# Feature-major projections: from 512 features and three products to halves of 256 features and two products

## The diff under test

29 of the 33 feature-major blocks, those of `PAIRED`, are computed in another order. A block is done as two halves of 256 features, each over all of x, with four pieces each; the host arranges the weights of these blocks to suit. The high and the low part of x now lie in one tile, and a weight's high part is multiplied with both in one matmul of 512 columns, which fills a whole bank: one half of the bank for x's high part, one for the low part. The weight's low part is multiplied with x's high part as before, 256 columns, and added to the first half of the bank. So there are two matmuls where there were three, with 768 columns in all as before. VectorE adds the two halves of each bank with a reduction and then multiplies by the token scales in a further instruction; it waits for a block twice, after each half.

```diff
--- before.py
+++ after.py
@@ -45,6 +45,10 @@
     COL_AT[_k] = (_n, _w)
     _n += _w
 COL_N = _n
+
+
+PAIRED = {"ev_in": (1, 2, 3, 4, 5, 15, 6, 7, 8, 9, 10), "od_in": (1,), "ab_in": (10, 12, 9, 11, 13, 0, 1, 2, 3),
+          "nsa_in": (4, 5, 6, 8, 0, 1, 2, 3)}
 
 M_G = [0, 384, 768]
 M_C = 1152
@@ -191,8 +195,8 @@
         self.hi = [sb(f"whi{i}", [128, HALF], F32R)[:, :] for i in range(NSPLIT)]
         self.lo = [sb(f"wlo{i}", [128, HALF], F32R)[:, :] for i in range(NSPLIT)]
         self.x = sb("xres", [128, 2, D])
-        self.xhi = sb("xhi", [128, 16, 256], F32R)
-        self.xlo = sb("xlo", [128, 16, 256], F32R)
+        self.xx = sb("xx", [128, 2, 16, 256], F32R)
+        self.xhi, self.xlo = self.xx[:, 0, :, :], self.xx[:, 1, :, :]
         self.cst = sb("cst", [128, whole(C_N)])
         self.col = sb("col", [128, whole(COL_N)])
         self.st = sb("st", [128, 768])
@@ -1623,6 +1627,31 @@
             t = self.e.scalar_tensor_tensor(out=o, in0=halves(b.t), scalar=scale, in1=r, op0=MUL, op1=MUL)
         t.then_inc(*self.up("scaled", tag, nb, q, frees=[b]))
 
+    def pair_block(self, outs, tag, nb, scale=None, *events):
+
+
+        for q in range(2):
+            self.proj(2)
+            for event in events:
+                self.wait_ge(*event)
+            self.evict_pair(outs[q], tag, nb, q, scale)
+
+    def evict_pair(self, out, tag, nb, q, scale=None):
+        m, e = self.m, self.e
+        o = out if len(out.shape) == 3 else halves(out)
+        self.wait_ge("acc", tag, nb, q)
+        for f in range(2):
+            b = self.bank("acc", tag, nb, q, f)
+            e.tensor_reduce(o[:, f, :], b.t.rearrange("p (a n) -> p n a", a=2), AX.X, ADD).then_inc(
+                *self.up("summed", tag, nb, q, f, frees=[b]))
+        self.wait_ge("summed", tag, nb, q, 1)
+        r = bc(m.rb[:, :].unsqueeze(1), [128, 2, 256])
+        if scale is None:
+            t = e.tensor_tensor(o, o, r, MUL)
+        else:
+            t = e.scalar_tensor_tensor(out=o, in0=o, scalar=scale, in1=r, op0=MUL, op1=MUL)
+        t.then_inc(*self.up("scaled", tag, nb, q))
+
     def evict_small(self, out, tag, n):
         self.wait_ge("acc", tag, 0)
         b = self.bank("acc", tag, 0, 0)
@@ -1791,14 +1820,17 @@
         self.bg(self.entry_first())
         e.memset(m.l1_xa[:, :, 0:3], 0.0).then_inc(*self.up("l1_zero"))
         self.proj(4)
-        self.proj(2)
+        self.proj(1)
         self.entered()
         self.finish()
-        for nb in range(3):
-            for q in range(2):
-                k = nb * 4 + q * 2
-                self.evict(m.l1_xa[:, k:k + 2, 3:259], "l1_xa", nb, q)
-            self.proj((2, 4, 0)[nb])
+        xa = lambda nb, q: m.l1_xa[:, nb * 4 + q * 2:nb * 4 + q * 2 + 2, 3:259]
+        for q in range(2):
+            self.evict(xa(0, q), "l1_xa", 0, q)
+        self.proj(1)
+        self.evict_pair(xa(1, 0), "l1_xa", 1, 0)
+        self.proj(2)
+        self.evict_pair(xa(1, 1), "l1_xa", 1, 1)
+        self.pair_block([xa(2, 0), xa(2, 1)], "l1_xa", 2)
         self.wait_ge("const_in")
         lam = m.c("ev_lam", 0, 12)
         c8, s1, s2 = m.cell(12, "lam_c8"), m.cell(12, "lam_s1"), m.cell(12, "lam_s2")
@@ -1818,13 +1850,14 @@
         self.finish()
         for tag, dst, scale in (("l1_q", m.l1_r, SQ), ("l1_k", m.l1_i, None)):
             for nb in range(3):
-                if (tag, nb) == ("l1_k", 2):
-                    self.bg(self.lru_to_lhs())
+                k = nb * 4
+                if (tag, nb) != ("l1_k", 2):
+                    self.pair_block([dst[:, k:k + 2, :], dst[:, k + 2:k + 4, :]], tag, nb, scale, ("l1_y", 2))
+                    continue
+                self.bg(self.lru_to_lhs())
                 self.proj(4)
                 for q in range(2):
-                    k = nb * 4 + q * 2
-                    self.wait_ge("l1_y", 2)
-                    self.evict(dst[:, k:k + 2, :], tag, nb, q, scale)
+                    self.evict(dst[:, k + 2 * q:k + 2 * q + 2, :], tag, nb, q, scale)
         self.finish()
         self.bg(self.attention1(), R1[2])
         self.out_part("ev_out", 0, [0, 1, 2])
@@ -1836,10 +1869,7 @@
 
     def silu_blocks(self, n, dst, tag):
         for nb in range(n):
-            self.proj(4)
-            for q in range(2):
-                k = nb * 4 + q * 2
-                self.evict(dst[:, k:k + 2, :], tag, nb, q)
+            self.pair_block([dst[:, nb * 4 + q * 2:nb * 4 + q * 2 + 2, :] for q in range(2)], tag, nb)
             for q in range(2):
                 k = nb * 4 + q * 2
                 d = dst[:, k:k + 2, :]
...
@@ -2129,16 +2158,18 @@
         e.tensor_scalar(oml, lb, -1.0, 1.0, MUL, ADD).then_inc(*self.up("lb", 4))
         for H in range(2):
             for part in range(3):
-                self.proj(4)
+                z = [m.l3_z[:, part * 4 + q * 2:part * 4 + q * 2 + 2, 3:259] for q in range(2)]
                 if H == 0 and part == 0:
+                    self.proj(4)
                     self.entered()
                     self.wait_all("l2")
                     e.memset(m.l3_z[:, :, 0:3], 0.0).then_inc(*self.up("l3_zero"))
-                for q in range(2):
-                    k = part * 4 + q * 2
-                    if H:
-                        self.wait_ge("conv", 0, part, 3, 3)
-                    self.evict(m.l3_z[:, k:k + 2, 3:259], "l3_z", 3 * H + part, q)
+                    for q in range(2):
+                        self.evict(z[q], "l3_z", 0, q)
+                elif H == 0:
+                    self.pair_block(z, "l3_z", part)
+                else:
+                    self.pair_block(z, "l3_z", 3 + part, None, ("conv", 0, part, 3, 3))
                 if H == 0:
                     self.bg(self.conv(0, (part,)))
             self.proj(4)
@@ -2158,15 +2189,15 @@
                     self.step()
                 self.rate = R3[2]
             for i in range(3):
-                self.proj(4)
-                while g == 0 and ("z", i) not in self.f:
-                    self.step()
-                if i < 2:
-                    if g == 0:
-                        self.wait_ge("conv", 1, i, 3, 3)
-                    for q in range(2):
+                for q in range(2):
+                    self.proj(2)
+                    while g == 0 and ("z", i) not in self.f:
+                        self.step()
+                    if i < 2:
+                        if g == 0:
+                            self.wait_ge("conv", 1, i, 3, 3)
                         dst = (m.l3_q, m.l3_f)[i][g]
-                        self.evict(dst[:, q * 512:(q + 1) * 512], ("l3_q", "l3_f")[i], g, q)
+                        self.evict_pair(dst[:, q * 512:(q + 1) * 512], ("l3_q", "l3_f")[i], g, q)
                 if (g, i) == (0, 0):
                     self.rate = R3[1]
             if g == 0:
...
@@ -2389,10 +2420,7 @@
         self.finish()
         self.bg(self.attention4(), R4[0])
         for i in range(4):
-            self.proj(4)
-            for q in range(2):
-                k = i * 4 + 2 * q
-                self.evict(m.l4_q[:, k:k + 2, :], "l4_q", i, q, SQ)
+            self.pair_block([m.l4_q[:, i * 4 + 2 * q:i * 4 + 2 * q + 2, :] for q in range(2)], "l4_q", i, SQ)
             self.f.add(("q", i))
         self.rate = R4[1]
         for n in range(4):
...
@@ -2644,11 +2672,36 @@
                             self.mm(out, h[:, o:o + 128], xhi[:, k, :], start=first and f % 2 == 0, stop=False)
                             self.mm(out, h[:, o:o + 128], xlo[:, k, :], start=False, stop=False)
                             t = self.mm(out, l[:, o:o + 128], xhi[:, k, :], start=False, stop=last)
-                t.then_inc(*self.done("used", p, also=("acc", *tag) if last else None))
+                t.then_inc(*self.done("used", p, also=[("acc", *tag)] if last else ()))
                 self.tick()
         if tail:
             self.two_tiles(name, [(tag, tiles[i], 4 * i, i == 0, i == n - 1) for i in range(n - tail, n)],
                            lambda k, tt: ready(k), lhs)
+
+    def block(self, tag, name, i, mode, ready, head=None):
+        if i in PAIRED[name]:
+            self.project_pair(tag, name, i, ready)
+        else:
+            self.project(tag, name, range(i * 4, i * 4 + 4), mode, ready, head=head)
+
+    def project_pair(self, tag, name, block, ready):
+
+
+        m = self.m
+        for half in range(2):
+            b = [self.take("acc", "acc", *tag, half, f) for f in range(2)]
+            for i in range(4):
+                p, h, l = self.expect(name, 4 * block + 2 * half + i // 2, i % 2 * HALF)
+                for j in range(4):
+                    k = 4 * i + j
+                    self.wait_ge(*ready(k))
+                    for f in range(2):
+                        o = j * 256 + f * 128
+                        self.mm(halves(b[f].t), h[:, o:o + 128], m.xx[:, :, k, :], start=k == 0, stop=False)
```

(57 more changed lines are left out.)

## What the kernel has to compute

```python
def even_layer(x, norm, w_in, conv_w, conv_b, w_a, b_a, w_i, b_i, lam, w_out):
    h = rms_norm(x, norm)
    z = h @ w_in
    xa, ga, q, k, v, gb = jnp.split(z, split_points(EVEN_SIZES), axis=-1)
    ya = rg_lru(causal_conv(xa, conv_w, conv_b), w_a, b_a, w_i, b_i, lam) * jax.nn.silu(ga)
    yb = dilated_attention(q, k, v) * jax.nn.silu(gb)
    return jnp.concatenate([ya.astype(x.dtype), yb.astype(x.dtype)], axis=-1) @ w_out
...
def odd_layer(x, norm, w_in, w_alpha, b_alpha, head_norm, v_norm, w_s, b_s, w_out):
    h = rms_norm(x, norm)
    z = h @ w_in
...
def _even_mixer(u, w_in, lb, conv_w, a_log, dt_bias, hgrn_g, gdn_g, w_out):
    z = (u @ w_in).astype(jnp.float32)
...
def _nsa_mixer(u, w_in, cmp_pos, cmp_w1, cmp_w2, w_out):
    z = (u @ w_in).astype(jnp.float32)
...
def _swiglu(u, w_gu, w_down):
    gate, up = jnp.split(u @ w_gu, 2, axis=-1)
    return (jax.nn.silu(gate) * up) @ w_down
```

## Baseline

| | before |
|---|---|
| median of 3 runs | 3455.2 us (3455.07 to 3456.02) |
| profiled execution, its time | 3455.32 us |
| profiled execution, its span | 3453.5 us |
| PE (TensorE matmul) busy | 3388.2 us, 98% |
| DVE (VectorE) busy | 1940.0 us, 56% |
| ACT (ScalarE) busy | 1580.0 us, 46% |
| chain that ended last | PE 92%, DVE 4%, ACT 2%, issue 1% |
| of it, the line of all matmuls (L2559) | 90% |
| HBM | 171 GB/s over the span |
| granted TensorE clock, mean | 0.995 of full speed |

### Profiler output for the unedited kernel

One profiled execution on the slowest core, in us unless ns is written; L12 is line 12 of the kernel. 1 busy time (PEld: TensorE's weight loads), 2 busy tenths in 40 slices (PEclk: granted clock), 3 DMA queues, 4 the chain that ended last, 5 costly groups with the idle time before them and its releaser, 6 DMA issues.

```text
span 3453.5 us, 44931 instructions
## 1 busy us (share of the span) xinstructions
PE 3388.2 (98%) x18960; PEld 2952.2 (85%) x18960; DVE 1940.0 (56%) x2509; ACT 1580.0 (46%) x2163; POOL 74.9 (2%) x74
## 2 busy tenths in 40 slices
PE   8999999999999999899999999999999899999998
PEld 8989988888989989778888888889987788888887
DVE  5764665566754747665444444554567645444455
ACT  4573454454542534454443444453455544444443
POOL 0000000000001020000000000000000000000000
PEclk9999999999999999999999999999999999999999
DMA  6455445555542424345555555555433455555554
GB/s 249 159 198 190 165 167 173 182 184 183 190 140 99 149 86 136 121 160 206 185 191 197 184 194 186 192 211 178 145 110 110 159 195 194 178 201 195 184 182 159
DMA packets 83370, 592.79 MB, mean 172 GB/s; under 512 B 9248, under 2 KB 9760, under 8 KB 12512
## 3 DMA queue, kind: packets, MB, share of 16 engines
q1 hardware_dynamic: 80880, 576.24, 48.1%
q0 software_dynamic: 2288, 13.67, 1.1%
HBM read 587.77 MB, written 2.10 MB: 171 GB/s over the span
## 4 chain that ended last, share of the span: by engine, by line
PE 92%; DVE 4%; ACT 2%; issue 1%; DMA 0%; POOL 0%; POOLq 0%; SPq 0%; DVEq 0%; ACTq 0%
PE ps L2559 90%; DVE wlo L1421 1%; ACT whi L604 1%; PE ps L3338 1%; PE ps L2679 0%; ACT sq L614 0%; PE ps L3313 0%; DVE l L1774 0%; DVE xres L1678 0%; DVE l L1753 0%; DVE l L1757 0%; DVE l L1752 0%; DVE xlo L1557 0%; DVE l L1756 0%; DMA raw<-in_ev_in 0%
## 5 line engine op out<-in xcount | busy, mean ns | idle before, releaser
L1421 DVE TENSOR_TENSOR wlo<-raw,whi 128x1024 fp32r<-128x1024 f32 x1091 | 1320.1, 1226 | 1016.4 <-ACT whi L604 1015.1
L604 ACT ACTIVATE whi<-raw 128x1024 fp32r<-128x1024 f32 x1091 | 1131.9, 1056 | 908.0 <-PE ps L2559 796.1
L2559 PE MATMUL ps<-whi,xhi 128*128 128x512 f32 x2592 | 1029.2, 397 | 16.8 <-DVE xlo L1557 5.9
L2559 PE MATMUL ps<-whi,xlo 128*128 128x512 f32 x2592 | 1012.8, 391 | 0.0
L2559 PE MATMUL ps<-wlo,xhi 128*128 128x512 f32 x2592 | 1011.6, 390 | 0.0
L2559 PE MATMUL ps<-xhi,whi 128*128 128x256 f32 x2160 | 624.3, 289 | 2.8 <-DVE xlo L1444 2.7
L2559 PE MATMUL ps<-xhi,wlo 128*128 128x256 f32 x2160 | 613.0, 284 | 0.0
L2559 PE MATMUL ps<-xlo,whi 128*128 128x256 f32 x2160 | 612.9, 284 | 0.0
L2559 PEld LDWEIGHTS ps<-whi,xhi 128*128 128x128 f32 x2592 | 488.5, 188 | 119.3 <-issue 12.8
L2559 PEld LDWEIGHTS ps<-whi,xlo 128*128 128x128 f32 x2592 | 487.8, 188 | 104.0
L2559 PEld LDWEIGHTS ps<-wlo,xhi 128*128 128x128 f32 x2592 | 488.7, 189 | 96.8
(11 more groups left out here) (343 smaller groups left out, 1774.4 us busy)
## 6 DMA issues: line engine op xcount, KB each, us to landing
raw<-in_ffn_gu SPq DMA_DIRECT2D x176, 1024.0 KB, 4.9
raw<-in_ffn_down SPq DMA_DIRECT2D x88, 1024.0 KB, 4.9
raw<-in_ab_in SPq DMA_DIRECT2D x64, 1024.0 KB, 4.9
raw<-in_ev_in SPq DMA_DIRECT2D x63, 1024.0 KB, 5.0
raw<-in_od_in SPq DMA_DIRECT2D x48, 1024.0 KB, 4.9
raw<-in_nsa_in SPq DMA_DIRECT2D x40, 1024.0 KB, 4.9
raw<-in_ev_out SPq DMA_DIRECT2D x16, 1024.0 KB, 5.0
raw<-in_od_out SPq DMA_DIRECT2D x16, 1024.0 KB, 4.8
```

Source lines behind the costliest of these rows:

```text
L604: self.e.activation(m.hi[i % NSPLIT][:, 0:w], m.raw[t % NRAW][:, off:off + w], ACT.Copy).then_inc(*self.up("hi", i))
L1421: self.e.tensor_tensor(m.lo[i % NSPLIT][:, 0:w], m.raw[t % NRAW][:, off:off + w], m.hi[i % NSPLIT][:, 0:w].bitcast(F32), SUB).then_inc(*se ...
L2559: return self.e.matmul(out, l, r, start=start, stop=stop, skip_group_check=True)
```

## Forecast, written ahead of the run

TensorE was taken to bound the kernel: about 24.7 us gained in matmuls, less about 2 us of stalls with VectorE's added work nearly all hidden, takes 3455 us to 3432 us, between 3422 and 3449 us.

## On the chip

The kernel needs nearly the same time, 0.31% less.

The kernel after the change takes 3445.18 us (median of 8 runs, 3442.25 to 3448.03), beside 3455.55 us before (8 runs): ratio 0.9969, 95% interval 0.9958 to 0.998. It is faster by 10.4 us, where a gain of 24.7 us in matmuls was counted and 23 us in all were forecast. The profiled execution took 3447.86 us, with a span of 3446.1 us against 3453.5 us before, so the trace holds a gain of 7.4 us to account for; the profiled execution is among the slowest of the eight.

What follows compares the result with a forecast made beforehand.

Steps and rivals of the forecast that it cites:

- a gain of 24.7 us in matmuls: 29 changed blocks, 64 groups each: 13.3 ns gained in each of 1856 groups, so TensorE gives back about 24.7 us.
- TensorE bounds the changed blocks, and fewer starts save time: Changed blocks: TensorE, busy 98% of the span, sets the time; each matmul has a fixed part of about 13 ns.
- A pair of 0.227 + 0.120 = 0.347 us replaces three of 0.120 us: Changed blocks: one 512-column and one 256-column matmul take 0.347 us where three took 0.360 us, 13.3 ns gained.
- A moving operand in two runs of 256 goes as fast as one of 512: 512-column matmuls of changed blocks: assumed that reading x's two parts as separate runs costs no extra time.
- VectorE's added work: Four reductions and two products replace two evictions: 2.7 us more per block, near 79 us in all, nearly all hidden.
- About 2 us of TensorE stalls: Allowance where VectorE is 70 to 75% busy and where it waits for a half block, then drains other work.
- The feared way to a slower time: VectorE's splits fall behind, TensorE starves 1.1 us per block, 32 us in all: 3462 us; chance of slower 0.07.

## Review

### Why the prediction was right in direction and wrong in size

The main cause of the measured outcome: a pair of one 512-column and one 256-column matmul takes 350.6 ns on average where three matmuls of 256 columns took 360 ns. Over 1856 pairs that is an estimated 17.4 us, and 9.4 us of it were given back by a TensorE that waits longer, up to 7.3 us of it for a VectorE that is later by its new sums. The trace shows 7.4 us of gain; the median of the runs, 10.4 us. Two terms of the forecast failed, by about 7 us each: the price of a pair and the allowance for TensorE's waits.

**TensorE bounds the changed blocks, and fewer starts save time: right.** With the same 768 columns in two starts instead of three the kernel became faster by 10.4 us, ratio 0.9969 (0.9958 to 0.998).

**"A pair of 0.227 + 0.120 = 0.347 us replaces three of 0.120 us": the first step that failed.** Both distances had been read from streams of one size. In alternation the pair ran at 346.7 ns in some stretches, at 353.3 ns in others, 350.6 ns on average, so about 7 us of the counted 24.7 us (13.3 ns in each of 1856 pairs) never came ((350.6 - 346.7) ns x 1856). The cause is the change of size, though it does not cost in every stretch. With the low part's product widened, so that all matmuls had 512 columns, the starts were 226.7 ns apart in the same blocks, and the kernel took 3627.88 us. With eight large ones ahead of eight small ones, the first five large ones were 229 to 236 ns apart and the last three 227 ns. That order brought the stretches of 353.3 ns per pair to 349.2 ns, but also those of 346.7 ns. The times show no gain clear of the scatter: 3445.21 us with the order alone, and without VectorE's sum 3438.00 us against 3440.60 us, with overlapping executions.

The Trainium skill, "TensorE: Matmul & The Clock Gate", section "Back-to-back issue gap", gives the gap of an isolated matmul by its columns, 518 cycles for 512 and 262 for 256 (216 and 109 ns at 2.4 GHz). The traces differ in two ways: 226.7 and 120.0 ns in steady streams, and up to 236 ns between the first 512s after 256s. The measurement decides.

**"A moving operand in two runs of 256 goes as fast as one of 512": right.** With x's high and low parts side by side the period stayed at 351.1 ns and the time at 3444.14 us.

**VectorE's added work: right in size. "About 2 us of TensorE stalls": the second step that failed.** A reduction took 682 ns and a product 692 ns in most places, and VectorE's busy time rose by 71.8 us where 79 us were forecast. The Trainium skill, "VectorE: DVE Perf Modes", section "The TRN2 errata — SBUF-src ops pay a fixed extra latency per instruction", gives 691 ns for a float32 `tensor_tensor` add of 512 elements; the product here, also a `tensor_tensor`, agrees with 692 ns, except for the 754 ns of one destination.

But the forecast took nearly all of this work for hidden and allowed only 2 us of TensorE stalls, where VectorE is 70 to 75% busy; the trace has 9.4 us more idle time than before. It came in other places: nearly all of it in the third and fourth mixer, where VectorE had been busy 59% (296.1 of 500 us, 900 to 1400 us) and 62% (88.4 of 142 us, 2428 to 2570 us). There TensorE waits for VectorE operations that stand behind reduction, product and split in program order: for two copies of 0.28 us it waited 2.86 us where it had waited 2.05 us before, and for a small product of the fourth mixer's attention 1.86 us where it had not waited. With the sum taken away and both waits per block left in, VectorE's busy time and most of the idle time went back (idle 49.1 us after 56.4 us), and the kernel took 3440.60 us, 4.6 us less. So the added work caused up to 7.3 of the 9.4 us. The other 2.1 us lie in the third mixer's input blocks. They fit two waits of 1.42 us that the trace before lacks, as TensorE was there at 1.2 GHz and came late; whether the earlier waits for half blocks have a part in them is not shown.

**The feared way to a slower time, VectorE falling behind by 1.1 us in every block, did not come.** In the first mixer's eleven changed blocks TensorE was idle for 0.1 us in all, before and after.

What stays open: taking the sum away and ordering by size gave 3438.00 us, 18.4 us below its kernel before (3456.35 us) and 6.3 us short of the count. About 4.6 us of that are the 349.2 ns which even this order leaves per pair ((349.2 - 346.7) x 1856), and TensorE was still idle for 2.8 us more than before the change (49.8 against 47.0 us); that the two come to 1.1 us more than the shortfall is within the scatter between executions. What inside TensorE a change of size disturbs, and why some stretches keep 346.7 ns all the same, was not tried.

### What to carry to other kernels

A distance between matmul starts holds for the stream that it was read from; before two sizes are added into a sum, look for the mixed stream in a trace. Keeping equal sizes together, eight and eight, gained only 1.4 of the 3.9 ns here. Merging matmuls to save the fixed part of a start is worth the difference of the real periods, 9 ns of 360 here, so the work that it moves to another engine has to be weighed against a gain of that size. An engine that is busy 60% of the time can still hold up the bound engine, where an operation for which that one waits stands behind its new work in program order; look for such operations, not at the busy share alone.

### What was not expected of the hardware

After eight matmuls of 256 columns, the next ones of 512 started 234, 236, 229, 233 and 231 ns apart (medians) before settling at 227 ns, at the full granted clock. In strict alternation this never settles, but locks: stretches of up to 319 pairs run at 346.7 or 353.3 ns per pair (in repeating patterns: 347, 347, 346 or 350, 343 for the one and 350, 360, 350 for the other, in ns, give or take 1), and change from one to the other only where other matmuls come between.
